# Attention kernel: finer TensorE tiles for logits, scores, weighted sums and denominators

## The diff under test

The matmuls of the logits ("ixa") and of the scores ("sc") go from four of 64x64 to eight of 64x32 per unit. An "ixa" unit now makes 32 queries by 8 heads instead of 128 queries by 2 heads, so that `rtmp` holds four heads by 32 queries on its partitions. The weighted sum "ixb" takes four heads in one matmul of 128x32 instead of one head in one of 64x64, in 2 units of 8 matmuls for each pair and key chunk instead of 4 units of 8. Values and denominators go from 128x64 to 128x32 tiles: the values take four matmuls where they took two, and the denominators of the query groups m = 1 to 3 go into separate partial sums for even and odd key tiles, two matmuls for each key tile, which VectorE adds with three more small instructions. The head weights are laid out by 16 small matmuls in each "kit" unit and copied from PSUM there. `RELUS` goes from 4 to 6. An "ixa" unit now waits for all four "qi" projections. The relaid-out weights of the output branch and the identity in the constants follow the new order of rows. The numbers in `LEAD` and `NUDGE` are all replaced (not shown), and so is the order of the work.

```diff
@@ -23,7 +23,7 @@
 PAIRS = 7
-RELUS = 4
+RELUS = 6
...
@@ -215,9 +215,15 @@
+def quarter(i, hh):
+
+    return (hh + 2 * (i % 2)) % 4
+
+
 def ixb_before(i, kc, hh):
-    return ("ixb",) + before(IX, IX_AT[i // 2, kc, hh], RELUS // 2)
+    x = before(IX, IX_AT[i // 2, kc, hh], RELUS // 2)
+    return ("ixb",) + (x[:2] + (x[2] // 2,) if len(x) > 1 else x)
...
@@ -243,7 +249,7 @@
             units += [(kind, i, kc, hh) for hh in range(4) for i in tiles]
-        units += [("ixb", p, kc, hh) for hh in range(4)] + [("ixe", i, kc) for i in tiles]
+        units += [("ixb", p, kc, b) for b in range(2)] + [("ixe", i, kc) for i in tiles]
     return units + [("range", i) for i in tiles]
...
@@ -455,11 +461,12 @@
             after.append(("pe", ("pv", m, hp, j - GROUP)))
-        part("pe", sum(2 * mm(at_cols(m, x)) + 0.02 for x in range(j, j + GROUP)), after, take=[("acc", m, hp, 0), ("acc", m, hp, 1)] if j == 0 else [])
+        sums = max(at_cols(m, x) for x in range(j, j + GROUP)) if m else sum(at_cols(m, x) for x in range(j, j + GROUP))
+        part("pe", sum(mm(at_cols(m, x)) for x in range(j, j + GROUP)) + mm(sums) + 0.03, after, take=[("acc", m, hp, 0), ("acc", m, hp, 1)] if j == 0 else [])
     elif kind == "dn":
         _, m, hp = u
         n = 4 * m + hp
-        part("dve", 1.85, [("pe", ("pv", m, hp, 4 * m + 4 - GROUP)), ("dve", ("ym", (n - 1) // 4, (n - 1) % 4))])
+        part("dve", 2.15 if m else 1.85, [("pe", ("pv", m, hp, 4 * m + 4 - GROUP)), ("dve", ("ym", (n - 1) // 4, (n - 1) % 4))])
     elif kind == "ym":
...
@@ -581,7 +588,7 @@
-    return {"sc": "quarters", "ixa": "quarters", "ixb": "quarters", "pv": "columns"}.get(unit[0], "whole")
+    return {"sc": "eighths", "ixa": "eighths", "ixb": "columns", "pv": "columns"}.get(unit[0], "whole")
...
@@ -858,6 +867,11 @@
+def weights_of(b):
+
+    return b.f32[:, 256:288].rearrange("p (r t s) -> p t r s", r=4, t=4)
+
+
 def pe_program(k, units):
...
@@ -899,7 +913,11 @@
             for t in range(4):
-                i = nc.tensor.transpose(b.bf16[:, t * 128:(t + 1) * 128], k.kn2[:, t, :], k.ident)
+                nc.tensor.transpose(b.bf16[:, t * 128:(t + 1) * 128], k.kn2[:, t, :], k.ident)
+            for r in range(4):
+                for c in range(4):
+                    i = nc.tensor.matmul(b.f32[32 * c:32 * c + 32, 256 + 8 * r:264 + 8 * r], k.ident[:, 32 * r:32 * r + 32],
+                                         k.wib[:, :, c:c + (c ^ 1) - c + 5:(c ^ 1) - c + 4], start=True, stop=True)
             i.then_inc(*done.on(u))
...
@@ -925,29 +943,33 @@
             pe.wait_ge(*by(("kit", kc)).at(("kit", kc)))
-            pe.wait_ge(*by(("qi", hh, m)).at(("qi", hh, m)))
-            for e in range(2):
-                for c in range(2):
-                    q, to = (i_ % 4) * 128 + 64 * c, 64 * (c ^ i_ % 2)
-                    i = nc.tensor.matmul(banks[e].f32[to:to + 64, 0:n], k.qiT[m % 2][64 * e:64 * e + 64, hh, q:q + 64],
+            for j in range(4):
+                pe.wait_ge(*by(("qi", j, m)).at(("qi", j, m)))
+            q = (i_ % 4) * 128 + 32 * quarter(i_, hh)
+            for c in range(4):
+                for s in range(2):
+                    e = s ^ c % 2
+                    i = nc.tensor.matmul(banks[s].f32[32 * c:32 * c + 32, 0:n], k.qiT[m % 2][64 * e:64 * e + 64, 2 * s + c // 2, q:q + 32],
                                          k.kiT2[64 * e:64 * e + 64, kc * 512:kc * 512 + n], start=True, stop=True)
-                i.then_inc(*done.on(("ixl", i_, kc, 2 * hh + e)))
+                    if c == 3:
+                        i.then_inc(*done.on(("ixl", i_, kc, 2 * hh + s)))
             done.name(u)
         elif kind == "ixb":
-            _, pair, kc, hh = u
+            _, pair, kc, half = u
             for t in range(2):
-                if hh == 0:
+                if half == 0:
                     bank(("sacc", 2 * pair + t, kc))
-                a = ("rl", 2 * pair + t, kc, hh)
-                pe.wait_ge(*by(a).at(a))
+                for hh in (2 * half, 2 * half + 1):
+                    a = ("rl", 2 * pair + t, kc, hh)
+                    pe.wait_ge(*by(a).at(a))
                 pe.wait_ge(*pool.at(("dw", 2 * pair + t)))
-            for e in range(2):
+            for s in range(2):
                 for t in range(2):
                     n = ix_cols(2 * pair + t, kc)
-                    for r in range(2):
-                        to = 64 * (r ^ t)
-                        i = nc.tensor.matmul(ps.of(("sacc", 2 * pair + t, kc)).f32[to:to + 64, 0:n], k.dw[t][64 * r:64 * r + 64, 2 * hh + e, :],
-                                             k.rtmp[64 * r:64 * r + 64, slot(2 * pair + t, kc, hh), e, 0:n], start=(hh == 0 and e == 0), stop=(hh == 3 and e == 1))
+                    for hh in (2 * half, 2 * half + 1):
+                        r = quarter(2 * pair + t, hh)
+                        i = nc.tensor.matmul(ps.of(("sacc", 2 * pair + t, kc)).f32[32 * r:32 * r + 32, 0:n], k.dw[t][:, 2 * r + s, :],
+                                             k.rtmp[:, slot(2 * pair + t, kc, hh), s, 0:n], start=(s == 0), stop=(s == 1))
             i.then_inc(*done.on(u))
...
@@ -956,11 +978,12 @@
             pe.wait_ge(*by(("k", j // 4)).at(("k", j // 4)))
-            for g in range(2):
-                for c in range(2):
-                    i = nc.tensor.matmul(banks[g].f32[64 * c:64 * c + 64, 0:n], k.kT[64 * g:64 * g + 64, j * 128 + 64 * c:j * 128 + 64 * c + 64],
+            for c in range(4):
+                for g in range(2):
+                    i = nc.tensor.matmul(banks[g].f32[32 * c:32 * c + 32, 0:n], k.kT[64 * g:64 * g + 64, j * 128 + 32 * c:j * 128 + 32 * c + 32],
                                          k.qT[m][64 * g:64 * g + 64, hp, c0:512], start=True, stop=True)
-                i.then_inc(*done.on(u + (g,)))
+                    if c == 3:
+                        i.then_inc(*done.on(u + (g,)))
             done.name(u)
...
@@ -969,13 +992,21 @@
             for j in range(j0, j0 + GROUP):
-                n = at_cols(m, j)
                 pe.wait_ge(*by(("v", j // 4)).at(("v", j // 4)))
                 pe.wait_ge(*dve.at(("sc", m, hp, j)))
-                for s in range(2):
+                n = at_cols(m, j)
+                for part in range(2):
                     for g in range(2):
-                        i = nc.tensor.matmul(ps.of(("acc", m, hp, s)).f32[64 * g:64 * g + 64, 512 - n:512], k.ones if s else k.V[:, j, 64 * g:64 * g + 64],
-                                             k.ptile[:, AT_AT[m, hp, j] % RING, g, 0:n], start=(j == 0), stop=(j == 4 * m + 3))
+                        to = 64 * part + 32 * g
+                        nc.tensor.matmul(ps.of(("acc", m, hp, 0)).f32[to:to + 32, 512 - n:512], k.V[:, j, 64 * g + 32 * part:64 * g + 32 * part + 32],
+                                         k.ptile[:, AT_AT[m, hp, j] % RING, g, 0:n], start=(j == 0), stop=(j == 4 * m + 3))
+            for j in range(j0, j0 + GROUP):
+                n = at_cols(m, j)
+                for part in (range(2) if m == 0 else [j % 2]):
+                    for g in range(2):
+                        to = 64 * part + 32 * g
+                        i = nc.tensor.matmul(ps.of(("acc", m, hp, 1)).f32[to:to + 32, 512 - n:512], k.ones[:, 0:32],
+                                             k.ptile[:, AT_AT[m, hp, j] % RING, g, 0:n], start=(j == 0 or j0 == 0 and m > 0), stop=(j == 4 * m + 3 or j == 4 * m + 2 and m > 0))
             i.then_inc(*done.on(u))
...
@@ -1202,11 +1234,8 @@
                 nc.vector.bn_aggr(out=mv[:, 4 * t:4 * t + 2], in_=st[:, 6 * t:6 * t + 6]).then_inc(*done.on(("var", m)))
-            wi = ps.of(u).f32[:, 0:288].rearrange("p (t n) -> p t n", t=4)[:, :, 64:72].rearrange("p (t e) n -> p t e n", e=2)
-            out = k.wi[:, 4 * m:4 * m + 4, :].rearrange("p (t e) n -> p t e n", e=2)
-            nc.vector.tensor_copy(out=out[:, :, 0, :], in_=wi[:, :, 0, :]).then_inc(*done.on(("wi", m)))
-            for half in range(2):
-                nc.vector.tensor_copy(out=out[64 * half:64 * half + 64, :, 1, :], in_=wi[64 - 64 * half:128 - 64 * half, :, 1, :]).then_inc(*done.on(("wi", m)))
+            v.wait_ge(*pe.at(("kit", m - 1)))
+            nc.vector.tensor_copy(out=k.wib, in_=ps.of(u).f32[:, 0:288].rearrange("p (t n) -> p t n", t=4)[:, :, 64:72]).then_inc(*done.on(("wib", m)))
         elif kind == "kn":
...
@@ -1335,7 +1365,15 @@
             v.wait_ge(*done.now())
-            nc.vector.reciprocal(out=k.rden, in_=k.dturn.rearrange("p (b n) -> p b n", b=16)[:, :, 0]).then_inc(*done.on(("rden", m, hp)))
+            sums = k.dturn.rearrange("p (b n) -> p b n", b=16)[:, :, 0]
+            if m > 0:
+                for half in range(2):
+                    nc.vector.tensor_copy(out=k.odd[64 * half:64 * half + 64], in_=sums[64 - 64 * half:128 - 64 * half]).then_inc(*done.on(("odd", m, hp)))
+                v.wait_ge(*done.now())
```

(54 more changed lines are left out.)

## What the kernel has to compute

```python
# IDX_HEADS = 8, IDX_DIM = 64, N_HEADS = 8, N_KV_HEADS = 2, HEAD_DIM = 64
logits = jnp.einsum("bqhd,bsd->bqhs", qib, ki)
score = jnp.einsum("bqh,bqhs->bqs", wib, jax.nn.relu(logits)) * idx_scale
score = jnp.where(causal[None], score, -jnp.inf)
_, sel = lax.top_k(score, k_sel)
...
att = jnp.einsum("bqgrd,bqkgd->bqgrk", qg, kg) * attn_scale
p = jax.nn.softmax(jnp.where(valid, att, -jnp.inf), axis=-1)
o = jnp.einsum("bqgrk,bqkgd->bqgrd", p, vg)
```

## Baseline

| | before |
|---|---|
| time, median of 3 runs | 1102.75 us (1096.8 to 1107.84) |
| profiled execution, time | 1105.06 us |
| its span (slowest core, core 4) | 1104.0 us |
| spans of the 8 cores | 1083.6 to 1104.0 us |
| PE busy | 1033.4 us (94%), 6557 matmuls |
| VectorE busy | 676.6 us (61%) |
| ScalarE busy | 500.3 us (45%) |
| GpSimd busy | 339.6 us (31%) |
| chain that ended last | PE 76%, issue 6%, DMA 5%, DVE 5%, POOL 4% |

### Its profile

One profiled execution on the slowest core, in us unless ns is written; L12 is line 12 of the kernel. 1 busy time (PEld: TensorE's weight loads), 2 busy tenths in 40 slices (PEclk: granted clock), 3 DMA queues, 4 the chain that ended last, 5 costly groups with the idle time before them and its releaser, 6 DMA issues.

```text
span 1104.0 us, 20375 instructions; the slowest of 8 cores (1083.6 to 1104.0 us)
## 1 busy us (share of the span) xinstructions
PE 1033.4 (94%) x6557; PEld 457.4 (41%) x6674; DVE 676.6 (61%) x1196; ACT 500.3 (45%) x693; POOL 339.6 (31%) x793
## 2 busy tenths in 40 slices
PE   8999899999989889679998999999999999999997
PEld 3445333433333334233343444444444444444443
DVE  1678879887878988568968765644224422442243
ACT  1768768788968855464522553501320032003200
POOL 6375555554502540004437543511001100110011
PEclk9999999999999989899999999999999999999999
DMA  9842586856856399897486855752442154215011
GB/s 143 139 62 32 81 164 165 169 132 162 169 111 119 58 101 88 103 163 281 155 308 206 286 194 206 258 175 82 153 153 76 58 172 153 74 61 172 1 58 39
DMA packets 51943, 151.28 MB, mean 137 GB/s; under 512 B 21664, under 2 KB 21920, under 8 KB 45728
## 3 DMA queue, kind: packets, MB, share of 16 engines
q1 hardware_dynamic: 44544, 114.70, 32.5%
q0 software_dynamic: 7296, 35.28, 23.0%
HBM read 147.32 MB, written 49.28 MB: 178 GB/s over the span
## 4 chain that ended last, share of the span: by engine, by line
PE 76%; issue 6%; DMA 5%; DVE 5%; POOL 4%; ACT 2%; another core or an unknown queue 1%; DVEq 0%; POOLq 0%; ACTq 0%; SPq 0%
PE psum L877 39%; PE psum L1037 20%; PE psum L1011 4%; PE psum L977 4%; PE psum L961 3%; PE psum L932 2%; PE psum L949 2%; DMA w_q<-w_q 1%; DMA sgr<-g_scr 1%; DMA w_cv<-w_cv 1%; DMA maskT<-junk 1%; ACT ptile L1103 1%; POOL tk L1504 1%; DMA w_o<-w_o_b 1%
## 5 line engine op out<-in xcount | busy, mean ns | idle before, releaser
L877 PE MATMUL psum<-mT,wup 128*128 128x512 bf16 x1000 | 222.0, 379 | 1.7 <-ACT rt L1154 0.4
L1037 PE MATMUL psum<-w_dn,upT 128*128 128x512 bf16 x1004 | 220.6, 379 | 1.1
L1154 ACT ACTIVATE rt<-psum 128x512 bf16<-128x512 f32 x128 | 76.3, 597 | 248.0 <-PE psum L877 243.0
L1103 ACT ACTIVATE ptile<-psum 128x1024 bf16<-128x1024 f32 (+3 forms) x160 | 136.3, 893 | 74.9 <-PE psum L961 74.5
L1037 PEld LDWEIGHTS psum<-w_dn,upT 128*128 128x128 bf16 x1024 | 100.2, 98 | 120.6
L877 PEld LDWEIGHTS psum<-mT,wup 128*128 128x128 bf16 x1024 | 99.8, 98 | 119.5 <-issue 0.6
L1420 DVE TENSOR_TENSOR upT<-rt 128x512 bf16<-128x512 bf16 x128 | 58.7, 463 | 136.2 <-ACT rt L1154 135.9
L1457 POOL TENSOR_SCALAR mv<-mv 128x1 f32<-128x1 f32 (+1 forms) x36 | 16.0, 445 | 382.5 <-DVE mv L1172 382.3
L1309 DVE TENSOR_SCALAR_CACHE_REDUCE junk<-score,tk 128x512 bf16<-128x512 f32 (+6 forms) x70 | 107.8, 1540 | 22.5 <-POOL tk L1500 11.0
L1180 DVE SCALAR_TENSOR_TENSOR xr<-xr,psum 128x512 f32<-128x512 f32 x64 | 43.7, 682 | 124.7 <-PE psum L1037 116.2
L1330 DVE TENSOR_TENSOR ptile<-ptile,maskT 128x1024 bf16<-128x1024 bf16 (+3 forms) x160 | 102.4, 675 | 27.9 <-ACT ptile L1103 17.6
(11 more groups left out here) (112 smaller groups left out, 1261.6 us busy)
## 6 DMA issues: line engine op xcount, KB each, us to landing
wup<-w_up_b SPq DMA_DIRECT2D x32, 1024.0 KB, 5.1
g_scr<-sgs SPq DMA_DIRECT2D x32, 512.0 KB, 5.2
sgr<-g_scr SPq DMA_DIRECT2D x32, 512.0 KB, 5.3
w_up_b<-w_up POOLq DMA_DIRECT2D x16, 512.0 KB, 7.3
xr<-x SPq DMA_DIRECT2D x16, 512.0 KB, 5.3
h_scr<-nn SPq DMA_DIRECT2D x16, 512.0 KB, 5.2
xr<-h_scr SPq DMA_DIRECT2D x16, 512.0 KB, 3.4
out<-nn SPq DMA_DIRECT2D x32, 256.0 KB, 2.8
```

Source lines behind the costliest of these rows:

```text
L877: i = nc.tensor.matmul(p, w(c), x[:, c, :], start=(c == 0), stop=(c == n - 1))
L1037: i = nc.tensor.matmul(b.f32, k.upT[f][:, t * 128:(t + 1) * 128], k.w_dn[f // 4][:, f % 4, half * 512:(half + 1) * 512], start=(f == 0), s ...
L1103: nc.scalar.activation(out=k.ptile[:, a % RING, :, 0:n], in_=ps.both(u + (0,), n), func=AF.Exp, scale=0.125).then_inc(*done.on(("exp", m, ...
L1154: nc.scalar.activation(out=k.rt[n % 3], in_=ps.of(u).f32, func=AF.Relu).then_inc(*done.on(u))
```

## A guess before measuring

TensorE was taken to bound the first 600 us. Savings of 27 us, against up to 9 us of shape switches and 2 us of small weight matmuls, left 16 us: 1102.75 - 16 = 1087 us, range 1069 to 1108 us.

## On the chip

Change in run time: +1.8%.

| | before | after |
|---|---|---|
| time, median | 1100.88 us (4 runs) | 1123.97 us (4 runs, 1110.22 to 1128.12) |
| ratio, with 95% interval | | 1.0184 [1.0131, 1.0237] |
| spans of the 8 cores, profiled execution | 1083.6 to 1104.0 us | 1098.2 to 1121.4 us |
| mean granted TensorE clock of the cores | 0.990 | 0.975 |
| time at the half clock, mean of the cores | 17 us | 52 us |

The kernel became slower by 1.8%, some 20 us, where a gain of 16 was forecast. The ratios compare fast executions alone, so one of the four of after (1128.12 us, over 1.5% above the fastest) is left out of this one. The clock row comes from the granted clock of each core; the times at the half clock (1.2 GHz instead of 2.4) are summed from the trace's record of it, without the stretch at the very end of the program. Every core is slower, by 5 to 34 us.

The account below looks back on a forecast made before the run.

Parts of the forecast that it names:

- Only matmuls that fall away save time: 27 us: TensorE, attention: halved weighted sums save 14 us, halved denominators of m = 1 to 3 some 13 us; other matmuls keep column time.
- The fear that eight small matmuls with their loads would not fit into 0.21 us: Scores and logits: at 64x64 pace per matmul both double, giving 1135 us; chance of slower by over 1%: 0.16.
- More shape switches, up to 9 us: TensorE: logits and weighted sums no longer share a shape; 38 units at 0.12 us a side cost up to 9 us.
- TensorE sets the pace, and a few of the freed microseconds turn into waits: First 600 us: TensorE bounds; VectorE and ScalarE keep all evictions, denominators add perhaps 4 us on VectorE, few freed microseconds lost.
- The one stretch named as bound by TensorE: 150 to 200 us: TensorE busy 48.82 of 50 us, VectorE 44.03, ScalarE 38.08; taken as showing TensorE's pace.
- The new order should take some waits away: First 600 us: six relu slots and the new order of work should remove some waits; no size given.

## Review

### Why the prediction was wrong

**What decided.** The change did remove TensorE time, and the kernel still became 1.8% slower (1123.97 us). The main cause, with half of the loss, is what the new order of work did to the DMAs: the transposes of the top-k masks now collide with large weight copies that GpSimd issues next to them. On the slowest core of the profiled execution mask 13 landed after 20.4 us instead of 3.7, the bisection on VectorE waited 18.2 us for it, and TensorE was busy for 2.3 of 20 us. The last mask landed 31 to 61 us after its issue on every core, against 8 to 11 us on six of eight before, and in the same stretch the fetch of TensorE's instructions stood still on three cores, for 17 to 26 us. With GpSimd's copies held back until the masks had landed, the kernel took 1109.21 us: 10.6 of the 20 us came back, the last mask landed in 3.6 to 3.8 us, mask 13 in 3.5 to 7.4 us, and the stalls were gone. The same hold in the kernel before changed nothing (ratio 1.0005), so the damage belongs to the changed kernel.

**"Only matmuls that fall away save time: 27 us."** The pace was right. The weighted sums of 512 columns went from 448 to 224, and a 64x32 matmul takes about 28 ns, half of the 54 ns of a 64x64. The fear that eight small matmuls with their loads would not fit into 0.21 us did not come true: they take 0.226 us, where four of 64x64 took 0.216 to 0.240 us.

**"More shape switches, up to 9 us."** Right in size: the plan has 442 changes of shape instead of 374, and one takes about 0.09 us on the chip, some 6 us in all.

**"TensorE sets the pace, and a few of the freed microseconds turn into waits."** This step failed. With the removed matmuls put back in the same order of work, and the copies still held back, the kernel took 1124.17 us, so 27 us of TensorE time were worth 14.8 us (9 to 20 by the intervals), and some 12 turned into waits. The one stretch named as bound by TensorE (48.8 of 50 us busy) didn't stand for the first 600 us: evictions and exponentials ran close behind, and TensorE's idle time there grew from 41 to 64 us (mean of the cores). The scores' waits for ScalarE on one core went from 4.8 us in 5 pieces to 16.5 us in 19. The plan at build time says the same: TensorE 21.2 us less busy, 18.0 us more idle, an end at 1085.1 instead of 1088.3 us.

**"The new order should take some waits away."** This step failed too, and the sum had no term for what came instead. First the collisions and the instruction fetch, above: 10.6 us. Second the clock: the new gaps bring TensorE to 1.2 GHz, 52 us of a core's time in the mean, against 17 before; part of it lies in the stalls, and with the copies held back 38 us are left. With dummy matmuls in 11 us of the planned gaps as well, the half-clock time fell to 18 us, so the gaps are its cause there. The ratio fell from 1.0088 to 1.0055, 3.6 us, which the intervals don't separate from nothing.

**What stays open.** The forecast was 16 us below the kernel before and the result 20 us above it. Of these 36 us, the extra waits make some 12, the collisions 10.6 and the clock 3.6, if that is more than noise; about 10 us stay open, if these parts may be added. After both repairs the kernel is still 0.55%, 6 us, above the one before. After 350 us no PSUM bank is free for a filler in the first half, and some gaps and some half-clock time remain there; they are the likely rest, but no run shows it.

### What to carry to other kernels

TensorE time taken out where evictions run close behind was worth about half here, and the gaps that it leaves lower the clock, at a cost that is still open; look at which wait ends last there, and count the half-clock stretches in the trace after each change. When a change reorders the work, follow the DMAs too: see what is issued within a microsecond of each transpose or other small-packet transfer, and let bulk copies that nobody waits for come after it has landed. Look at the slowest core by itself, as its cause can be another than that of the most striking stall. A plan that knows neither the clock nor contention will rate an order too well: here it saw a gain of 3 us where the chip lost 20.

### What the runs showed of the hardware

- A transpose of a 128x2048 mask from SBUF landed in 3.6 to 3.8 us when alone, and in up to 60.8 us beside a copy in 32 KB packets and a load in 8 KB packets.
- TensorE can stand still with no engine to wait for while the DMA engines are full: an instruction packet of 16 KB, fetched in 0.9 to 2.5 us elsewhere, took 17.0 us on one core and came 37 us after the last one on another. TensorE stood for 16.9 to 26.2 us on three cores and went on 1.3 to 1.6 us after a packet had landed. With the copies held back the longest stop of this kind was 5.0 us.
- Eight 64x32 matmuls of 512 columns take 0.226 us, four of 64x64 take 0.216 to 0.240 us; a change of tile shape takes about 0.09 us (0.309 instead of 0.216 us to the next start).
- After gaps of 0.2 to 0.6 us between groups of small matmuls the granted clock fell from full to half on a core; with the gaps filled by thrown-away matmuls, the same stretch kept 1.00.
